# Causal mask added in PSUM by matmuls, and two evacuations moved from ScalarE to VectorE

### What is the reference?

```python
h = rms_norm(x, norm_g) * (1.0 + scale) + shift
xl, gl, q, k, v, ga = jnp.split(h @ w_in, cuts, axis=-1)
y_lru = rg_lru(causal_depthwise_conv(xl, conv_w, conv_b), ...) * silu(gl)
q, k = rms_norm(q, q_norm_g), rms_norm(k, k_norm_g)      # per head
gate = einsum("bhsd,bhnd->bhsn", q, k_mean)              # k_mean: mean of each block of 256 keys
top_idx = top_k(where(past, gate, -inf), 3)
s_past = einsum(q, k[top_idx]) * scale
s_own = where(k_pos <= q_pos, einsum(q, k_own) * scale, -inf)
p = softmax(concatenate([s_past, s_own]))
y_att = (p_past @ v_past + p_own @ v_own) * silu(ga)
out = x + gate_ada * (concatenate([y_lru, y_att]) @ w_out)
```

### What was edited?

The constants get three more 128x128 matrices: the mask `mk` (-30000 where key > query, else 0), an identity with its halves swapped, and the mask with its halves swapped; DVE copies them to `MASKN`. After the score matmuls of a diagonal tile four more matmuls of 64 rows and 128 columns are accumulated on its diagonal square: identity x mask and swapped identity x swapped mask, for each of the two heads, with one key (`mchain`) in common that keeps them in order. The four GpSimd multiplications of each diagonal group go. For `j >= 4` the copies of the transposed choices and penalties are made by DVE in place of ACT.

```diff
@@ _consts
+    mk = np.where(k > q, -30000.0, 0.0).astype(np.float32)
+    c[:, C_MASKN:C_MASKN + 128] = mk
+    isw = np.zeros((128, 128), np.float32)
+    isw[np.arange(128), (np.arange(128) + 64) % 128] = 1.0
+    c[:, C_MASKN + 128:C_MASKN + 256] = isw
+    c[:, C_MASKN + 256:C_MASKN + 384] = np.concatenate([mk[64:128], mk[0:64]], axis=0)
@@ setup
+    P.op("dve", lambda e: e.tensor_copy(MASKN[:].rearrange("p a b -> p (a b)"), CST[0][:, C_MASKN:C_MASKN + 384]), r=[CST[1]], w=["CB"])
@@ j >= 4
-                    P.op("act", lambda e, SELT=SELT, ob=ob: e.activation(SELT[0][0:16, :], psb(ob)[0:16, 0:256], AF.Copy), r=[("ps", ob)], w=[SELT[1]], c=0.3)
-                    P.op("act", lambda e, UNST=UNST, ob=ob: e.activation(UNST[0][0:48, :], psb(ob)[0:48, 256:512], AF.Copy), r=[("ps", ob)], w=[UNST[1]], c=0.3)
+                    P.op("dve", lambda e, SELT=SELT, ob=ob: e.tensor_copy(SELT[0][0:16, :], psb(ob)[0:16, 0:256]), r=[("ps", ob)], w=[SELT[1]], c=0.2)
+                    P.op("dve", lambda e, UNST=UNST, ob=ob: e.tensor_copy(UNST[0][0:48, :], psb(ob)[0:48, 256:512]), r=[("ps", ob)], w=[UNST[1]], c=0.2)
@@ scores: stop=True becomes stop=not dg_, and behind them
+                        dg_ = (i == j)
...
+                        if dg_:
+                            mc = slot * 256 + (0 if t % 2 == 0 else 128)
+                            seq_ = [(ba, 0, 0, False), (bb, 64, 0, False), (ba, 0, 1, True), (bb, 64, 1, True)]
+                            for (bk_, r0_, var_, last_) in seq_:
+                                lw_ = CB[r0_:r0_ + 64, C_IDENT:C_IDENT + 128] if var_ == 0 else MASKN[r0_:r0_ + 64, 1, :]
+                                rh_ = MASKN[r0_:r0_ + 64, 0, :] if var_ == 0 else MASKN[r0_:r0_ + 64, 2, :]
+                                P.op("pe", lambda e, bk_=bk_, mc=mc, last_=last_, lw_=lw_, rh_=rh_: e.matmul(
+                                    PS[bk_][:, mc:mc + 128], lw_, rh_, start=False, stop=last_),
+                                    r=["CB"], w=[("ps", bk_), "mchain"], c=0.06, md="r")
@@ behind the exponentials
-                    if diag:
-                        for (c0, c1) in [(0, 128), (384, 512)]:
-                            P.op("pool", lambda e, b=b, c0=c0, c1=c1: e.tensor_tensor(PTA[b][0][:, c0:c1], PTA[b][0][:, c0:c1], TRI, ALU.mult),
-                                 r=[PTA[b][1], "CB"], w=[PTA[b][1]], c=0.4)
-                            P.op("pool", lambda e, b=b, c0=c0, c1=c1: e.tensor_tensor(PTBb[b][0][:, c0:c1], PTBb[b][0][:, c0:c1], TRI, ALU.mult),
-                                 r=[PTBb[b][1], "CB"], w=[PTBb[b][1]], c=0.4)
```

More of the change, by code:

```diff
@@ L20 @@
 C_IDENT, C_TRI, C_ESEL, C_ONES4, C_DCOR, C_ONES64, C_IND2, C_IND4, C_NBM, NCON = (
-    0, 128, 256, 1280, 1336, 1464, 1528, 1530, 1658, 1786)
+    0, 128, 256, 1280, 1336, 1464, 1528, 1530, 1658, 2170)
 NCB = 1658
+C_MASKN = 1786
 P_CT, P_BADA, P_NORMG, P_CONVW, P_CONVB, P_LBA, P_LBI, P_LAM, P_GQ, P_GK, NPAR = (
@@ L265, in build_program @@
     NBM = sb("NBM", [128, 128], F32)
+    MASKN = sb("MASKN", [128, 3, 128], BF16)
     XT = sb("XT", [128, 2, 1024], F32)
@@ L737, in build_program @@
                         rk = [QP_k] if (j >= 4 and i < j) else [qk_key(hp)]
-                        P.op("pe", lambda e, ba=ba, slot=slot, t=t, qlo=qlo, qhi=qhi, rhs_t=rhs_t, hp=hp: e.matmul(
-                            PS[ba][:, slot * 256 + qlo:slot * 256 + qhi], QKG[0:64, 4 + hp, t * 128:(t + 1) * 128], rhs_t[0:64, qlo:qhi], start=True, stop=True),
+                        dg_ = (i == j)
+                        P.op("pe", lambda e, ba=ba, slot=slot, t=t, qlo=qlo, qhi=qhi, rhs_t=rhs_t, hp=hp, dg_=dg_: e.matmul(
+                            PS[ba][:, slot * 256 + qlo:slot * 256 + qhi], QKG[0:64, 4 + hp, t * 128:(t + 1) * 128], rhs_t[0:64, qlo:qhi], start=True, stop=not dg_),
                             r=rk + [qk_key(4 + hp)], w=[("ps", ba)], c=0.19, md="r")
-                        P.op("pe", lambda e, bb=bb, slot=slot, t=t, qlo=qlo, qhi=qhi, rhs_t=rhs_t, hp=hp: e.matmul(
-                            PS[bb][:, slot * 256 + qlo:slot * 256 + qhi], QKG[64:128, 4 + hp, t * 128:(t + 1) * 128], rhs_t[64:128, qlo:qhi], start=True, stop=True),
+                        P.op("pe", lambda e, bb=bb, slot=slot, t=t, qlo=qlo, qhi=qhi, rhs_t=rhs_t, hp=hp, dg_=dg_: e.matmul(
+                            PS[bb][:, slot * 256 + qlo:slot * 256 + qhi], QKG[64:128, 4 + hp, t * 128:(t + 1) * 128], rhs_t[64:128, qlo:qhi], start=True, stop=not dg_),
                             r=rk + [qk_key(4 + hp)], w=[("ps", bb)], c=0.02, md="r")
+                        if dg_:
[7 more added lines that the diff above has]
+                                    r=["CB"], w=[("ps", bk_), "mchain"], c=0.06, md="r")
                     diag = (grp[0][3] == j)
```

### What did one profiled run look like?

How to read it: one execution, slowest core, us unless ns; L and a number is a source line. 1 busy time by engine, 2 the same in 40 slices (tenths; PEclk the granted TensorE clock), 3 DMA queues, 4 the chain that set the end, 5 groups by cost and what they waited for, 6 DMA issues and landing times.

```text
span 1254.7 us, 23249 instructions; the slowest of 8 cores (1242.6 to 1254.7 us)
## 1 busy us (share of the span) xinstructions
PE 988.0 (79%) x7248; PEld 486.9 (39%) x7248; DVE 721.1 (57%) x1416; ACT 691.9 (55%) x1338; POOL 262.6 (21%) x380
## 2 busy tenths in 40 slices
PE   0268887978858988898962988878885899889896
PEld 0133443433434444444421433334333454444443
DVE  1145666574789655454433475757578975544443
ACT  3137676664544455665635576756554455665663
POOL 5012221222233211111111222212123321111111
PEclk9999899898967999897875999989996698889897
DMA  9994111000023411010213010100002342011010
GB/s 195 177 177 79 34 34 34 18 1 1 1 68 118 169 68 40 31 68 1 68 51 118 18 52 17 51 17 2 1 1 68 109 162 77 26 52 68 1 69 34
DMA packets 25367, 74.54 MB, mean 59 GB/s; under 512 B 2336, under 2 KB 8480, under 8 KB 25248
## 3 DMA queue, kind: packets, MB, share of 16 engines
q1 hardware_dynamic: 16416, 59.68, 14.3%
q0 software_dynamic: 8832, 13.37, 7.2%
HBM read 69.64 MB, written 16.78 MB: 69 GB/s over the span
## 4 chain that ended last, share of the span: by engine, by line
PE 60%; DVE 12%; issue 9%; DMA 8%; ACT 6%; POOL 3%; DVEq 0%; another core or an unknown queue 0%; ACTq 0%; POOLq 0%; SPq 0%
PE PS L487 16%; PE PS L790 9%; PE PS L738 6%; PE PS L592 4%; PE PS L766 4%; PE PS L763 4%; DMA VT<-w_ada 4%; PE PS L771 3%; PE PS L711 2%; POOL SM L565 2%; DVE OV L715 2%; PE PS L769 2%; DMA XT<-w_out 2%; PE PS L507 2%; PE PS L741 2%
## 5 line engine op out<-in xcount | busy, mean ns | idle before, releaser
L487 PE MATMUL PS<-OV,WI 128*128 128x512 bf16 x1280 | 331.2, 401 | 42.1 <-ACT OV L478 13.3
L747 ACT ACTIVATE OV<-PS 128x512 bf16<-128x512 f32 (+2 forms) x352 | 175.5, 504 | 247.5 <-PE PS L741 124.1
L487 PEld LDWEIGHTS PS<-OV,WI 128*128 128x128 bf16 x1280 | 121.7, 101 | 189.9 <-issue 87.2
L763 PE MATMUL PS<-OV,VT 128*64 128x256 bf16 (+1 forms) x576 | 165.7, 306 | 29.5 <-DVE OV L774 12.4
L565 POOL TENSOR_TENSOR SM<-SM 128x8 f32<-128x8 f32 x64 | 112.2, 1754 | 322.8 <-DVE SM L562 270.5
L749 ACT ACTIVATE OV<-PS 128x512 bf16<-128x512 f32 (+2 forms) x352 | 175.1, 504 | 1.1 <-PE PS L741 0.7
L766 PE MATMUL PS<-OV,VT 128*64 128x256 bf16 x576 | 163.1, 308 | 4.7 <-POOL OV L755 2.5
L753 POOL TENSOR_TENSOR OV<-OV,CB 128x128 bf16<-128x128 bf16 x128 | 59.7, 467 | 491.9 <-ACT OV L747 489.6
L769 PE MATMUL PS<-OV,CB 128*64 128x256 bf16 x576 | 157.6, 307 | 0.0
L771 PE MATMUL PS<-OV,CB 128*64 128x256 bf16 x576 | 156.2, 303 | 0.0
L715 DVE TENSOR_TENSOR OV<-QKG,PS 128x512 bf16<-128x512 bf16 (+1 forms) x96 | 61.7, 643 | 102.3 <-PE PS L711 102.0
(11 more groups left out here) (141 smaller groups left out, 1707.2 us busy)
## 6 DMA issues: line engine op xcount, KB each, us to landing
XT<-x SPq DMA_DIRECT2D x60, 512.0 KB, 4.0
out<-XT SPq DMA_DIRECT2D x32, 512.0 KB, 2.8
XT<-w_out SPq DMA_DIRECT2D x16, 512.0 KB, 3.5
WI<-w_in POOLq DMA_DIRECT2D x6, 1024.0 KB, 73.1
QKG<-w_ada POOLq DMA_DIRECT2D x8, 512.0 KB, 26.7
YL<-x SPq DMA_DIRECT2D x4, 512.0 KB, 18.7
VT<-w_ada POOLq DMA_DIRECT2D x8, 256.0 KB, 48.7
OV<-con SPq DMA_DIRECT2D x1, 893.0 KB, 7.4
```

The source lines that it names most:

```text
L487: P.op("pe", lambda e, ft=ft, kt=kt, bank=bank, HT=HT: e.matmul(PS[bank][:, :], WI[:, kt, ft * 128:(ft + 1) * 128], HT[:, kt, :], start=(k ...
L747: P.op("act", lambda e, b=b, ba=ba, c0=c0, c1=c1: e.activation(PTA[b][0][:, c0:c1], PS[ba][:, c0:c1], AF.Exp), r=[("ps", ba)], w=[PTA[b][1]])
L763: P.op("pe", lambda e, t=t, qlo=qlo, qhi=qhi, pa=pa, st=st, last=last, hp=hp, ob=ob: e.matmul(PS[ob][0:64, qlo:qhi], VT[:, t, hp * 128:hp ...
```

### What were the times without the change?

| | |
|---|---|
| time, median of 2 runs | 1257.07 us (1255.54 to 1258.6) |
| the profiled execution's own time | 1256.34 us |
| its span, slowest of 8 cores | 1254.7 us (cores 1242.6 to 1254.7) |
| TensorE matmuls | 988.0 us busy (79%), 7248 of them |
| VectorE (DVE) | 721.1 us (57%) |
| ScalarE (ACT) | 691.9 us (55%) |
| GpSimd (POOL) | 262.6 us (21%) |
| chain that ended last, by engine | PE 60%, DVE 12%, issue 9%, DMA 8%, ACT 6%, POOL 3% |

### Did it help?

The edit saved 2.9% of the run time.

The changed kernel takes 1218.17 us (median of 11 runs), the kernel before, timed beside it, 1255.43 us (median of 10). The ratio is 0.9705, with a 95% interval of 0.9676 to 0.9733: 3% faster, some 37 us. In some executions one die has a lower granted clock and takes longer; the ratios here leave those out, the medians in us don't.

The account below looks back on a forecast made before the run. It took TensorE to set the pace in the attention stages: 18 us of exposed mask matmuls less 10.6 us of removed GpSimd waits, copies about zero, about +7 us, to 1264 us; range 1244 to 1282 us in 8 cases of 10.

Parts of the forecast that it names:

- the frame of the sum: In the attention stages: mask matmuls added, 18 us exposed, less 10.6 us of removed waits for GpSimd, about +7 us.
- The way to the other side: Shorter exponential-to-second-product path lets the scheduler close neighbouring waits, masks fill idle slots: about 1243 us; over 2% faster given 0.05.
- 10.6 us of waits removed: TensorE's waits for GpSimd's 256 triangular multiplications, 8.1 + 2.5 us in the whole run, would go.
- 18 us exposed: Of 15 to 28 us TensorE time for 512 mask matmuls in diagonal groups, 18 us would not fall into idle time.
- upper bound of 28 us: Top of the 15 to 28 us of TensorE time counted for 256 pairs of mask matmuls in the diagonal groups.
- the 0.10 us between two score matmuls: In the last diagonal group, starts at 1235.63 and 1235.73 us, taken as the distance between pairs of 64x128 by 128 columns.
- The copies: Moving 64 evacuations of about 0.36 us from ACT to DVE takes some 23 us from ACT; counted as about zero.
- the two attention stretches: 500 to 590 and 590 to 640 us; TensorE sets the pace, busy 81.13 of 90 and 46.62 of 50 us.

### Why was the prediction wrong?

The prediction took 1264 us: 18 us for the mask matmuls that TensorE would not hide, less 10.6 us of waits for GpSimd, and nothing for the copies. The kernel took 1218.17 us, 3% less than before, outside the range of 1244 to 1282 us and on the other side.

- **The main cause is the new static order.** The list scheduler plans the whole program anew once the four multiplications leave it. The same work, mask by matmuls and no multiplications, took 1264.5 us in the order planned for the kernel before and 1213.6 us in the new one: 4.0% less, some 50 us. Taking the multiplications out of the old order altogether gained 0.2% (ratio 0.9978, 0.9953 to 1.0003). The new order is good only without them: with the multiplications put back into it the kernel took 1288.2 us. So the new work costs 9 us in the old order (1264.5 against 1255 us) and the new order takes 50 us off that.
- **What in the order costs, and through what.** In the old order the selection chain of the next head (a matmul, a product on VectorE, the next matmul) sits late, near the end of the head before it; in 14 places three or four selection matmuls follow one another with nothing between, and in the new order nowhere. That the plan put the chain there because it kept room for the multiplications is read from the timeline, where both run at the same time; no run shows it. In the head looked at, TensorE then does little for two to three microseconds, and its granted clock falls to 0.50, the lower of its two levels: 256-column matmuls that lasted 0.27 us last 0.42 us behind it. Moving the selection matmuls forward on TensorE, and nothing else, brought 1264.5 us to 1234.3 us. Idle time stayed (254.9 and 252.3 us, means of 8 cores) and busy time fell from 1003.2 to 972.1 us, while the mean granted clock rose from 0.900 to 0.932, that is 251 us at 1.2 GHz against 166 us. So these 31 of the 50 us came through the clock. The Trainium skill ("TensorE: Matmul & The Clock Gate", section "A second HAM failure mode: psum-queue depth-cycling") tells of a kernel whose short idle times between groups of matmuls make the clock swing between its levels. The trace agrees: 0.94 and 0.68 us of waiting on either side of one selection matmul stand ahead of a fall.
- **The other 19 us** aren't settled. The new order has 14 us less idle time than the old one with the selection matmuls moved forward (238.5 against 252.3 us), and some 11 us less busy time. How the mask matmuls alternate between the halves of the array was tried and stayed undecided (0.9788, 0.9698 to 0.9878, against 0.9824, 0.9759 to 0.9889). Nor was it run whether moving the selection matmuls forward brings the same 31 us while GpSimd still multiplies, without any mask matmul.
- **The step that failed** is the frame of the sum: it priced the change within the order of before. For that program the sum came out, 1264 us forecast and 1264.5 us measured, but in part by luck, since two terms were too large and offset each other, as the next points show. The way to the other side did name the scheduler, but gave it only the 10.6 us "and a few more", 1243 us; it was worth some 50 us, most of it by a higher granted clock, for which the prediction had no term.
- **The term "10.6 us of waits removed"** was too large even in the old order: with the multiplications out, about 3 us were gained (0.22% of 1255 us; the interval reaches from a loss of 0.4 to a gain of 5.9 us). Other waits took their place: on core 3 the value matmuls waited 19.2 us for VectorE's copy of a finished head, in place of 12.4 us.
- **The term "18 us exposed"** for 512 mask matmuls was near: in the old order, adding them cost 1.0% (1.0074 less 0.9978), about 12 us, give or take 4. Its upper bound of 28 us rested on a misreading: the 0.10 us between two score matmuls was the time behind one of 256 columns on the same half of the array, not the distance of two of 128 columns; pairs of mask matmuls follow at 0.05 to 0.06 us.
- **The copies** were rightly counted as nothing: alone they gave a ratio of 1.0003 (0.9981 to 1.0025). (The prediction has ScalarE busy "55 to 62%" in the two attention stretches; its rows give 62% in both.)
- **What stood in the trace before and got no price:** the granted clock of 0.84 and 0.85 in the two attention stretches of the slowest core. 140 us at those values hold some 44 us at 1.2 GHz. Nor did 29.1 us of waits of scores and selection matmuls for VectorE's products, almost three times the waits for GpSimd.

### What carries over to other kernels?

Where a scheduler orders the program, as here, a change of one operation can change the whole order: take the sum for the old order as one case, and ask what the plan had arranged around the operation that leaves. To tell the two apart, run the new work in the old order; that one run separated a loss of 0.7% from a gain of 3.3%. And idle time on TensorE should be read with the granted clock beside it: here the same sum of idle time, lying closer together, cost a second time, in the slower matmuls behind it.

### What was not expected of the hardware?

With the idle time of TensorE unchanged in sum (21.8 and 21.0 us in the blocks 4 to 7 of one sequence, core 4), spreading it alone raised the granted clock from 0.91 to 0.97 and shortened the stretch from 189.1 to 179.0 us. A pair of mask matmuls of 64x128 by 128 columns, one on either half of the array, followed the pair before it at 0.05 to 0.06 us, half of the 0.10 us that a score matmul of 128 columns started behind one of 256 columns on the same half.
